# Form stores of a fused decoder block's MLP issued by SyncE between its weight loads, with fewer and earlier VectorE steps

## The chip, the cores and the metric

The kernel runs on one core of one Trainium2 chip. The metric is the device time of one launch in microseconds (us), lower is better. An engine here is one of TensorE (PE, with its weight loads PEld), VectorE (DVE), ScalarE (ACT), GpSimd (POOL) and SyncE (SP). Each runs its own list of instructions in order, and they wait for one another through semaphores. A suffix q in the profile (SPq, ACTq) marks what an engine's sequencer issues, DMAs above all.

## The reference

One decoder block on x of 512 tokens by 2048 features, in float32. First comes a mixer sub-layer (three parallel head groups and an output projection), then the channel sub-layer, which is the part that the change concerns:

```python
h = rms_norm(x, g_pre_mlp[l]) * (1.0 + scale2) + shift2
u = jax.nn.relu(h @ w_mlp_up[l])            # 2048 -> 8192
y = (u * u) @ w_mlp_down[l]                 # 8192 -> 2048
x = x + gate2 * rms_norm(y, g_post_mlp[l])
```

## The kernel before, in words

Up to about 985 us the kernel computes the mixer sub-layer. The rest is the MLP: the up projection to about 1703 us, then the down projection.

**Products.** Both projections use a form of Strassen's method on 2 by 2 blocks: seven products in place of eight, of sums of weight quarters (OP_A: A11, A12, S1, S4, S3, S2, A22) with sums of activation quarters (OP_B: B11, B21, T1, B22, T3, T2, T4). Every float32 operand is split in two, a rounded high part (w_hi) and the rest (w_lo), and each product is made of three matmul terms. The hidden width is cut into UNITS = 32 units. Each unit has OPS = 7 products, each of 24 matmuls of 256 columns. The units run in a loop of BLOCK = 4 per pass.

**The ring.** Operands sit in a ring of RING = 4 slots, so operand p + 4 is made after product p (place, operand). On ACT, `op_high` (L1740) waits until the product that used the slot is done and rounds the weights to w_hi. On DVE, `op_low` (L2408) then subtracts to get w_lo, and the PE's `product` waits for that. The sums S1, S3, S2, S4 are made by DVE in `weight_sum` (L2424, L2426, L2429, L2432), after products 2, 3, 4 and 5 of the unit ahead of their own.

**What follows a unit's products.** ACT copies product 0 out of PSUM (`first_product`, L1827). DVE combines the seven products into four quarters of u: `comb`, one instruction after product 1, five after product 5 (L2638 to L2645), one after product 6 (L2647). After product 0 of the next unit, ACT applies relu and square (`finish_unit`, L1800, L1804). DVE then forms T1 to T4 of the squared quarters (`form_sums`, L2438 to L2443, after product 1), ACT rounds seven forms to f_hi (`forms_high`, L1812, after product 2), DVE makes f_lo (`form_low`, L2452, after product 4), and ACT issues two stores of f_hi and f_lo, 896 KB each, to a DRAM tensor u2f (`store_forms`, L1820, after product 6). There is one f_hi and one f_lo buffer: `forms_high` of a unit waits until the stores of the unit before have landed (f_stored).

**The SP queue.** `load_unit` waits until the low parts of all operands of the units up to two before are made (op_lo), then issues four loads of 512 KB (L790). So the loads of unit U go out when DVE has made w_lo of operand 6 of unit U - 2, which is after product 2 of that unit. The down projection starts with `load_down` (L804) and with fourteen loads of forms from u2f (`load_first_form`, L817) of 1 MB each, in the same queue. ACT's issues are in a queue of their own (q10, SP's is q1).

The names that the change touches are SUM_AFTER, N_COMBS, COMB_OF, OP_BANK, FORMS, `comb_no`, `op_bank`, `form_sums`, `form_low`, `comb`, `after_product` on ACT and on DVE, `store_forms` on ACT and now on SP, and `dn_sum`.

Of the kernel before, what the change touches and what calls it, by code (L numbers as in the profile page):

```python
# [30 lines left out]
P = 128  # L31
# [3 lines left out]
TT = T // P  # L35
# [40 lines left out]
SUMS = ("S1", "S3", "S2", "S4")  # L76
T_SUMS = ("T1", "T3", "T2", "T4")
# [7 lines left out]
N_COMBS = 7  # L85
COMB_OF = (0, 1, 5, 6, 3, 2, 7)
COMB_AFTER_START = (13, 3, 8, 14, 6, 11, 7)
# [7 lines left out]
DN_COMB = (0, 1, 0, 2, 3, 5, 6)  # L95
# [3 lines left out]
FORMS = ("B11", "B22", "B21", "T1", "T2", "T3", "T4")  # L99
# [140 lines left out]
def build(nc, x, x_turned, columns_in, positions, pos_columns, w_mod_first, w_mod, w_in, w_key,  # L240
# [9 lines left out]
    u2f = nc.dram_tensor("u2f", (P, 2, OPS, UNITS, TOK), F32, kind="Internal").ap()  # L250
# [5 lines left out]
    with ExitStack() as ctx:  # L256
# [166 lines left out]
        U_B12, U_B11, U_B22, U_B21, U_T1, U_T2, U_T3, U_T4 = range(8)  # L423
# [114 lines left out]
        def comb_no(n, k, i):  # L538

            if at_start(i) and n < 2:  # L540
                return START_COMB[n][k - 1]
            return i * (BLOCK * N_COMBS) + (N_COMBS * n + k)

        def op_bank(n, m, i):

            b = START_BANK[n, m] if at_start(i) and n < 2 else m
            return psum[:, 4 * (1 - TURN_HALF) + b if b < 4 else 4 * TURN_HALF + b - 4, 0:TOK]
# [16 lines left out]
        ident_ready, cols_in, pos_in, x_landed = sem("ident_ready"), sem("cols_in"), sem("pos_in"), [sem(f"x_landed{t}") for t in range(TT)]  # L564
# [28 lines left out]
        exp_warm = sem("exp_warm")  # L593
# [87 lines left out]
        def _(sp):  # L681
# [203 lines left out]
        def _(pool):  # L885
# [3 lines left out]
            nc.gpsimd.affine_select(out=ident[:], in_=ident[:], compare_op=ALU.not_equal, fill=1.0, base=0,  # L889
                                    pattern=[[-1, P]], channel_multiplier=1).then_inc(ident_ready, 1)  # L890
# [114 lines left out]
        def _(pe):  # L1005
# [398 lines left out]
            def down(n, m, kb):  # L1404

                c, j = divmod(n, 2)
                first = isinstance(kb, int) and kb == 0
                p = dn_op(n, m, kb)
                pe.wait_ge(op_lo, p + 1)
                if n < 2:  # L1410
                    pe.wait_ge(form_landed[m][j], kb * 16 + 16)
                if j == 0 and first and c == 0:
                    if m == 0:
                        pe.wait_ge(p1_ready, UNITS)
                    elif DN_COMB[m]:
                        pe.wait_ge(comb_ready, N_COMBS * (UNITS - 1) + DN_COMB[m])
# [26 lines left out]
        def _(act):  # L1443
# [217 lines left out]
            nc.scalar.activation(stat[:, 0, 0:1], eps_c[:], ACT.Exp).then_inc(exp_warm, 1)  # L1661
# [133 lines left out]
            def finish_unit(n, i):  # L1795

                unit = i * BLOCK + n
                act.wait_ge(comb_ready, comb_no(n, N_COMBS, i))
# [5 lines left out]
                nc.scalar.activation(uf[:, 0:QUADS, :], u, ACT.Square).then_inc(u_sq_ready, 1)  # L1804

            def forms_high(n, i):

                unit = i * BLOCK + n
                act.wait_ge(f_formed, unit + 1)
                if not at_start(i) or n:  # L1810
                    act.wait_ge(f_stored, unit * 32)
                nc.scalar.activation(f_hi[:], uf[:, U_B11:, :], ACT.Copy).then_inc(f_hi_ready, 1)  # L1812

            def store_forms(n, i):

                unit = i * BLOCK + n
                act.wait_ge(f_lo_ready, unit + 1)
                act.wait_ge(f_hi_ready, unit + 1)
                for hl, part in enumerate((f_hi[:].bitcast(F32), f_lo[:])):
                    act.dma_start(u2f[:, hl, :, bass.ds(unit, 1), :], part.rearrange("p (f u) b -> p f u b", u=1)).then_inc(f_stored, 16)  # L1820
# [18 lines left out]
            def after_product(n, m, i, last=False):  # L1839
# [4 lines left out]
                if last and p >= BLOCK * OPS:  # L1844
                    dn_high(0, p - BLOCK * OPS, 0)
                else:
                    op_high(*operand(p, i), i)
                if at_start(i) and n == 2:
                    if m == 1:
                        forms_high(0, 0)  # L1850
                    if m == 3:
                        store_forms(0, 0)
# [5 lines left out]
                if at_start(i) and n < 2:  # L1858
                    return
                if m == 0:  # L1860
                    if at_start(i) and n == 3:
                        store_forms(1, 0)
                    finish_unit(n - 1, i)
                if m == 2:
                    forms_high(n - 1, i)
                if m == 6:
                    store_forms(n - 1, i)
# [8 lines left out]
            def after_down(n, m, kb, last=False):  # L1876
# [89 lines left out]
        def _(dve):  # L1966
# [467 lines left out]
            def form_sums(n, i):  # L2434
# [3 lines left out]
                V.tensor_tensor(uf[:, U_T1, :], uf[:, U_B12, :], uf[:, U_B11, :], ALU.subtract).then_inc(t_summed, 1)  # L2438
                V.tensor_tensor(uf[:, U_T3, :], uf[:, U_B22, :], uf[:, U_B12, :], ALU.subtract).then_inc(t_summed, 1)
                dve.wait_ge(t_summed, unit * 3 + 2)  # L2440
                V.tensor_tensor(uf[:, U_T2, :], uf[:, U_B22, :], uf[:, U_T1, :], ALU.subtract).then_inc(t_summed, 1)
                dve.wait_ge(t_summed, unit * 3 + 3)
                V.tensor_tensor(uf[:, U_T4, :], uf[:, U_B21, :], uf[:, U_T2, :], ALU.subtract).then_inc(f_formed, 1)  # L2443

            def form_low(n, i):
# [6 lines left out]
                V.tensor_tensor(f_lo[:], uf[:, U_B11:, :], f_hi[:].bitcast(F32), ALU.subtract).then_inc(f_lo_ready, 1)  # L2452
# [9 lines left out]
            def dn_sum(n, k, kb):  # L2462
# [13 lines left out]
                elif k == 1:  # L2476
                    V.tensor_tensor(a21, a11, a21, ALU.subtract).then_inc(s_ready, 1)
# [7 lines left out]
            def after_down(n, m, kb, last=False):  # L2485
# [8 lines left out]
                if isinstance(kb, int) and kb == 0 and n == 0:  # L2494
                    if m == 1:
                        form_sums(BLOCK - 1, UNITS // BLOCK - 1)
                    if m == 2:
# [125 lines left out]
            def comb(n, m, i):  # L2623
# [3 lines left out]
                if m == 1:  # L2627
# [7 lines left out]
                    V.tensor_tensor(u[:, U_B11, :], op_bank(n, 1, i), p1_t[n % 2][:], ALU.add).then_inc(comb_ready, 1)  # L2635
                if m == 5:
# [6 lines left out]
                    V.tensor_tensor(u[:, U_B22, :], op_bank(n, 2, i), u3_t[n % 2][:], ALU.add).then_inc(comb_ready, 1)  # L2643
                    dve.wait_ge(comb_ready, comb_no(n, 4, i))
                    V.tensor_tensor(u[:, U_B12, :], op_bank(n, 3, i), u4_t[:], ALU.add).then_inc(comb_ready, 1)  # L2645
                if m == 6:
                    V.tensor_tensor(u[:, U_B21, :], op_bank(n, 6, i), u3_t[n % 2][:], ALU.add).then_inc(comb_ready, 1)  # L2647

            def after_product(n, m, i, last=False):
# [8 lines left out]
                if last and n == BLOCK - 1:  # L2658
                    if 1 <= m <= 3:
                        dn_sum(0, m - 1, 0)  # L2660
                elif 2 <= m <= 5:
                    weight_sum(n + 1, m - 2, i)
                if at_start(i) and n == 2:
# [4 lines left out]
                    if m == 5:  # L2668
# [4 lines left out]
                if m == 1:  # L2673
                    form_sums(n - 1, i)
                if m == 4:
# [145 lines left out]
```

## Time and profile before

| what | us |
|---|---|
| median of 3 runs | 2410.03 (2402.64 to 2410.34) |
| the profiled execution's own time | 2410.08 |
| its span, first to last instruction | 2408.3 |
| PE busy in the span | 2234.0 (93%) |
| DVE busy | 1851.3 (77%) |
| ACT busy | 975.9 (41%) |

"Busy" is time in which an engine executes. A number in brackets behind a row of the timeline is the idle time of that engine just before, with what ended it. PEclk is the TensorE clock that the chip granted, 1.00 being 2.4 GHz and 0.50 being 1.2 GHz.

### The profile page before, as it was taken

The numbers are of one execution on the slowest core, as the hardware profiler recorded it, in microseconds if no ns is written. First come the engines' busy times: TensorE is split into PE (matmuls) and PEld (weight loads), VectorE is DVE, ScalarE is ACT, GpSimd is POOL, SyncE is SP. The second block draws the span as 40 slices with busy tenths as digits, with TensorE's granted clock in tenths as the row PEclk, the third lists the DMA queues.
The fourth block names the chain that finished last, engine by engine and source line by source line (L and its number), as shares of the span: only waits on it lengthen the run. The fifth ranks groups of instructions, "written<-read, shape, count | busy, mean of one in ns | idle before, by whom it ended". The sixth has DMA issues, their size and how long they took to land.

```text
span 2408.3 us, 39332 instructions
## 1 busy us (share of the span) xinstructions
PE 2234.0 (93%) x15364; PEld 1994.7 (83%) x15364; DVE 1851.3 (77%) x2156; ACT 975.9 (41%) x1201; POOL 472.7 (20%) x310
## 2 busy tenths in 40 slices
PE   5998999999999999888999999999699999999996
PEld 1556777887778788888998898899699999999996
DVE  6649984996557774988888888888677787778788
ACT  4334324222346322754454455445333333333442
POOL 6443243543445000000000000000000021212115
PEclk8999999999999999999999999999899999999998
DMA  8877664335633595245454454545943726527324
GB/s 312 344 283 255 234 238 108 96 108 177 205 101 107 204 335 161 97 152 177 174 181 176 170 192 163 185 174 191 356 150 143 308 105 240 198 106 307 148 106 158
DMA packets 180661, 459.10 MB, mean 191 GB/s; under 512 B 17712, under 2 KB 76720, under 8 KB 168368
## 3 DMA queue, kind: packets, MB, share of 16 engines
q1 hardware_dynamic: 117104, 389.60, 45.0%
q10 hardware_dynamic: 63424, 67.64, 8.2%
q8 instruction: 95, 1.56, 0.3%
q14 instruction: 38, 0.31, 0.0%
HBM read 381.42 MB, written 75.51 MB: 190 GB/s over the span
## 4 chain that ended last, share of the span: by engine, by line
PE 47%; DVE 25%; issue 12%; ACT 7%; DMA 6%; ACTq 1%; DVEq 0%; POOL 0%; SPq 0%; PEldq 0%
PE psum L1016 15%; PE psum L1018 14%; PE psum L1017 14%; ACT w_hi L1740 4%; DVE f_lo L2452 3%; DMA u2f<-f_lo 2%; DVE w_lo L2408 2%; DVE score L2145 2%; DVE top L2144 2%; DVE w_lo L2459 1%; DMA gate_slab<-in_w_mod 1%; ACT u_st L1800 1%; DVE acc_b L2005 1%; ACTq L1820 1%; PE psum L1081 1%
## 5 line engine op out<-in xcount | busy, mean ns | idle before, releaser
L982 POOL TENSOR_TENSOR y_half<-y_half,part 128x512 f32<-128x512 f32 x44 | 87.1, 1989 | 1483.6 <-DVE y_half L2514 1483.6
L1016 PE MATMUL psum<-T_parts,w_hi 128*128 128x256 f32 x1024 | 291.8, 285 | 46.2 <-DVE w_lo L2408 39.5
L934 POOL TENSOR_TENSOR w_lo<-raw,w_hi 128x1024 fp32r<-128x1024 f32 (+1 forms) x96 | 235.1, 2454 | 360.0 <-ACT w_hi L1454 360.0
L1016 PE MATMUL psum<-w_hi,T_parts 128*128 128x256 f32 x1024 | 290.0, 283 | 1.9 <-DVE w_lo L2459 1.7
L1018 PE MATMUL psum<-w_hi,T_parts 128*128 128x256 f32 x1024 | 288.4, 282 | 0.0
L1017 PE MATMUL psum<-T_parts,w_hi 128*128 128x256 f32 x1024 | 288.3, 282 | 0.0
L1018 PE MATMUL psum<-T_parts,w_lo 128*128 128x256 f32 x1024 | 288.2, 281 | 0.0
L1017 PE MATMUL psum<-w_lo,T_parts 128*128 128x256 f32 x1024 | 288.2, 281 | 0.0
L1454 ACT ACTIVATE w_hi<-raw 128x1024 fp32r<-128x1024 f32 (+1 forms) x128 | 129.6, 1016 | 355.0 <-PE psum L1018 263.0
L1016 PE MATMUL psum<-h_hi,w_hi 128*128 128x512 f32 (+1 forms) x592 | 239.6, 405 | 14.3 <-issue 9.9
L1016 PE MATMUL psum<-w_hi,B_parts 128*128 128x256 f32 x768 | 221.2, 288 | 26.0 <-DVE w_lo L2459 17.4
L1016 PE MATMUL psum<-B_parts,w_hi 128*128 128x256 f32 x768 | 219.8, 286 | 20.0 <-DVE w_lo L2408 17.3
L1016 PEld LDWEIGHTS psum<-T_parts,w_hi 128*128 128x128 f32 x1024 | 194.1, 190 | 52.8 <-DVE w_lo L2408 39.1
L1017 PE MATMUL psum<-h_lo,w_hi 128*128 128x512 f32 (+1 forms) x592 | 237.2, 401 | 0.0
L1018 PE MATMUL psum<-h_hi,w_lo 128*128 128x512 f32 (+1 forms) x592 | 236.7, 400 | 0.0
L1017 PE MATMUL psum<-w_lo,B_parts 128*128 128x256 f32 x768 | 219.3, 286 | 0.0
L1018 PE MATMUL psum<-w_hi,B_parts 128*128 128x256 f32 x768 | 219.3, 286 | 0.0
L1017 PE MATMUL psum<-B_parts,w_hi 128*128 128x256 f32 x768 | 216.4, 282 | 0.0
L1018 PE MATMUL psum<-B_parts,w_lo 128*128 128x256 f32 x768 | 216.4, 282 | 0.0
L1016 PEld LDWEIGHTS psum<-w_hi,T_parts 128*128 128x128 f32 x1024 | 191.9, 187 | 2.9 <-DVE w_lo L2459 2.5
L1017 PEld LDWEIGHTS psum<-T_parts,w_hi 128*128 128x128 f32 x1024 | 194.2, 190 | 0.0
L1018 PEld LDWEIGHTS psum<-T_parts,w_lo 128*128 128x128 f32 x1024 | 194.1, 190 | 0.0
(357 smaller groups left out, 5711.5 us busy)
## 6 DMA issues: line engine op xcount, KB each, us to landing
raw<-in_w_in SPq DMA_DIRECT2D x88, 512.0 KB, 5.8
mod_ring<-in_w_mod_first SPq DMA_DIRECT2D x32, 1024.0 KB, 8.8
mod_slab<-in_w_mod SPq DMA_DIRECT2D x32, 1024.0 KB, 5.5
raw<-in_w_up_units SPq DMA_DIRECT2D x64, 512.0 KB, 4.3
unit_odd<-in_w_up_units SPq DMA_DIRECT2D x64, 512.0 KB, 5.2
raw<-in_w_down_units SPq DMA_DIRECT2D x64, 512.0 KB, 5.4
unit_odd<-in_w_down_units SPq DMA_DIRECT2D x64, 512.0 KB, 5.3
T_parts<-u2f SPq DMA_DIRECT2D x32, 1024.0 KB, 13.8
```

The lines of the kernel that those rows point to most:

```text
L934: nc.gpsimd.tensor_tensor(w_lo[:, s % RING, :, 0:n], raw[:, s % RING, :, 0:n], w_hi[:, s % RING, :, 0:n].bitcast(F32), ALU.subtract).then_ ...
L982: nc.gpsimd.tensor_tensor(y, y, part[:], ALU.add).then_inc(y_pool, 1)
L1016: nc.tensor.matmul(o, a_hi, b_hi, start=first, stop=False)
L1017: nc.tensor.matmul(o, a_hi, b_lo, start=False, stop=False)
L1018: return nc.tensor.matmul(o, a_lo, b_hi, start=False, stop=last)
L1081: last = nc.tensor.matmul(o[32 * j:32 * j + 32, :], blk_part[:, part, :], steps[:, k % STEP_SLOTS, :], start=part == 0, stop=part == 2)
L1454: nc.scalar.activation(hi, r, ACT.Copy).then_inc(hi_ready, 1)
L1740: nc.scalar.activation(w_hi[:, p % RING, :, :], op_source(n, m, i), ACT.Copy).then_inc(op_hi, 1)
L2144: ch.link(V.max(top8[:], score[:, t, :]))
L2145: ch.link(V.match_replace(score[:, t, :], top8[:], score[:, t, :], TAKEN))
L2408: V.tensor_tensor(w_lo[:, p % RING, :, :], op_source(n, m, i), w_hi[:, p % RING, :, :].bitcast(F32), ALU.subtract).then_inc(op_lo, 1)
L2452: V.tensor_tensor(f_lo[:], uf[:, U_B11:, :], f_hi[:].bitcast(F32), ALU.subtract).then_inc(f_lo_ready, 1)
```

## The change

The stores of the forms of units 0 to 29 are issued by SP, each pair directly behind the weight loads of a later unit; those of units 30 and 31 stay with ACT. The sums of the weights are made after products 0, 1, 3, 4 in place of 2, 3, 4, 5. Form sums move to after product 2, `forms_high` to after product 4 and `form_low` to after product 6. Two pairs of combining instructions and one pair of form sums become one instruction each, for which banks and quarters are put in another order. T3 in the stored forms changes its sign, and S3 in `dn_sum` with it. Two semaphores that nobody waited for go. In the diff, ACT's `store_forms` and `forms_high` lose nothing but the changed slices.

```diff
+SUM_AFTER = (0, 1, 3, 4)
-N_COMBS = 7
-COMB_OF = (0, 1, 5, 6, 3, 2, 7)
+N_COMBS = 5
+COMB_OF = (0, 1, 4, 4, 3, 2, 5)
+OP_BANK = (0, 4, 2, 3, 1, 5, 6)
-DN_COMB = (0, 1, 0, 2, 3, 5, 6)
+DN_COMB = (None, 3, None, 2, 1, 4, 4)
-FORMS = ("B11", "B22", "B21", "T1", "T2", "T3", "T4")
+FORMS = ("B12", "T1", "T2", "T3", "T4", "B11", "B21", "B22")
...
@@ SP
+            def store_forms(unit):
+                sp.wait_ge(f_lo_ready, unit + 1)
+                for hl, part in enumerate((f_hi[:].bitcast(F32), f_lo[:])):
+                    sp.dma_start(u2f[:, hl, 1:, bass.ds(unit, 1), :], part.rearrange("p (f u) b -> p f u b", u=1)).then_inc(f_stored, 16)
...
             with sp.Fori(1, UNITS // BLOCK) as i:
                 for n in range(BLOCK):
                     load_unit(n, i)
+                    store_forms(i * BLOCK + (n - BLOCK))
 
             load_down(0, 0)
+            store_forms(UNITS - 4)
             sp.wait_ge(f_stored, 2 * 16 * DN_PAIRS)
             load_first_form(0, 0)
             load_first_form(1, 0)
             load_down(1, 0)
+            store_forms(UNITS - 3)
...
@@ ACT, after_product
-                if m == 2:
+                if last and n == BLOCK - 1:
+                    if m == 3:
+                        forms_high(n - 1, i)
+                    if m == 6:
+                        store_forms(n - 1, i)
+                elif m == 4:
                     forms_high(n - 1, i)
-                if m == 6:
-                    store_forms(n - 1, i)
...
@@ ACT, after_down of the first pass
-                    if m == 2:
+                    if m == 3:
                         forms_high(BLOCK - 1, UNITS // BLOCK - 1)
-                    if m == 3:
+                    if m == 4:
                         store_forms(BLOCK - 1, UNITS // BLOCK - 1)
...
@@ DVE, form_sums
-                V.tensor_tensor(uf[:, U_T1, :], uf[:, U_B12, :], uf[:, U_B11, :], ALU.subtract).then_inc(t_summed, 1)
-                V.tensor_tensor(uf[:, U_T3, :], uf[:, U_B22, :], uf[:, U_B12, :], ALU.subtract).then_inc(t_summed, 1)
+                V.tensor_tensor(sums, uf[:, U_B12:U_B12 + 1, :].to_broadcast([P, 2, TOK]), quarters, ALU.subtract).then_inc(t_summed, 1)
...
@@ DVE, comb, product 5
+                    V.tensor_tensor(u2_t[:], op_bank(n, 5, i), p1_t[n % 2][:], ALU.add).then_inc(comb_ready, 1)
+                    V.tensor_tensor(u34_t[:], op_banks(OP_BANK[4], 2), u2_row.to_broadcast([P, 2, TOK]), ALU.add).then_inc(comb_ready, 1)
+                    V.tensor_tensor(u[:, C_22:C_12 + 1, :], op_banks(OP_BANK[2], 2), u34_t[:], ALU.add).then_inc(comb_ready, 1)
...
@@ DVE, after_product
-                if last and n == BLOCK - 1:
-                    if 1 <= m <= 3:
-                        dn_sum(0, m - 1, 0)
-                elif 2 <= m <= 5:
-                    weight_sum(n + 1, m - 2, i)
+                if m in SUM_AFTER:
+                    k = SUM_AFTER.index(m)
+                    if not (last and n == BLOCK - 1):
+                        weight_sum(n + 1, k, i)
+                    elif k < N_SUMS - 1:
+                        dn_sum(0, k, 0)
...
-                if m == 1:
+                if m == 2:
                     form_sums(n - 1, i)
-                if m == 4:
+                if m == 6:
                     form_low(n - 1, i)
```

## Rows read from the trace of the kernel before

**Rows 1.** Busy us: PE, PEld, DVE, ACT, POOL, PEclk, DMA share, GB/s.
```profile
1054.00:1702.70 648.70, 594.12 (x4897) 581.95 (x4896) 550.01 (x674) 316.94 (x321) 0.00 (x0) 1.00 0.52 182
```
**Rows 2.** Waits in 1054 to 1703 us: waiter, awaited; total us, times, longest.
```profile
ACT w_hi L1740 <- DVE unit_odd L2432: 127.5, 15, 8.9
DVE w_lo L2408 <- ACT w_hi L1740: 67.0, 114, 2.3
PE psum L1016 <- DVE w_lo L2408: 54.6, 60, 2.3
```
**Rows 3.** SP's timeline, issues of weight loads: start, us, what.
```profile
1054.15 1.94 SPq L790 DMA_DIRECT2D raw<-in_w_up_units  x4
...
1281.93 1.91 SPq L790 DMA_DIRECT2D raw<-in_w_up_units  x4
1304.04 1.91 SPq L790 DMA_DIRECT2D unit_odd<-in_w_up_units  x4
...
1702.70 1.75 SPq L804 DMA_DIRECT2D unit_odd<-in_w_down_units  x4
```
**Rows 4.** ACT's timeline in one unit.
```profile
1294.16 1.06 ACT L1740 ACTIVATE w_hi<-unit_odd 128x1024 fp32r<-128x1024 f32 x1 [8.87 <-DVE unit_odd L2432]
1294.37 0.38 ACTq L1820 DMA_DIRECT2D u2f<-f_hi  x1
1294.91 0.46 ACTq L1820 DMA_DIRECT2D u2f<-f_lo  x1
...
1302.84 1.71 ACT L1812 ACTIVATE f_hi<-uf 128x1792 fp32r<-128x1792 f32 x1 [2.02 <-DVE uf L2443]
1304.45 1.99 ACT L1740 ACTIVATE w_hi<-raw 128x1024 fp32r<-128x1024 f32 x2
```
**Rows 5.** DVE's timeline in the same unit.
```profile
1287.98 2.02 DVE L2452 TENSOR_TENSOR f_lo<-uf,f_hi 128x1792 f32<-128x1792 f32 x1
1289.92 0.42 DVE L2638 TENSOR_TENSOR strassen<-psum,p_t 128x256 f32<-128x256 f32 x1
...
1291.70 1.22 DVE L2408 TENSOR_TENSOR w_lo<-s_tmp,w_hi 128x1024 fp32r<-128x1024 f32 x1
1292.83 1.22 DVE L2432 TENSOR_TENSOR unit_odd<-unit_odd 128x1024 f32<-128x1024 f32 x1
...
1302.64 1.22 DVE L2408 TENSOR_TENSOR w_lo<-unit_odd,w_hi 128x1024 fp32r<-128x1024 f32 x1
```
**Rows 6.** Busy time around one unit's stores, then its loads; last two columns DMA share, GB/s.
```profile
1295.25:1300.75 5.50, 5.05 (x43) 4.85 (x42) 3.71 (x4) 5.16 (x6) 0.00 (x0) 1.00 0.99 333
...
1304.04:1305.00 0.96, 0.96 (x11) 0.96 (x10) 0.95 (x1) 0.96 (x2) 0.00 (x0) 1.00 0.00 0
1305.00:1310.75 5.75, 5.75 (x50) 5.75 (x50) 5.22 (x5) 2.39 (x3) 0.00 (x0) 1.00 0.98 360
```
**Rows 7.** Stores in 1250 to 1400 us, all of L1820: issue to landing.
```profile
DMA to landing us min/median/max: 4.2/5.2/6.3
```
**Rows 8.** The turn to the down projection: ACT's waits for the stores, then PE's stall.
```profile
1711.12 0.38 ACTq L1820 DMA_DIRECT2D u2f<-f_hi  x1
...
1738.79 1.70 ACT L1812 ACTIVATE f_hi<-uf 128x1792 fp32r<-128x1792 f32 x1 [19.73 <-DMA u2f<-f_lo]
...
1744.93 0.58 PE L1016 MATMUL psum<-w_hi,B_parts 128*128 128x256 f32 x1 [15.40 <-DVE w_lo L2459]
```
**Rows 9.** Busy time in the turn, three of its stretches (PEclk third from last).
```profile
1728.00:1732.00 4.00, 1.53 (x13) 1.32 (x12) 0.00 (x0) 0.00 (x0) 0.00 (x0) 1.00 1.04 414
1732.00:1736.00 4.00, 0.00 (x0) 0.00 (x0) 0.00 (x0) 0.00 (x0) 0.00 (x0) 0.68 1.04 409
...
1748.00:1752.00 4.00, 4.00 (x26) 4.00 (x25) 2.85 (x3) 1.22 (x2) 0.00 (x0) 0.69 1.05 400
```
**Rows 10.** Down projection, a DVE instruction of 512 columns.
```profile
1760.17 0.68 DVE L2514 TENSOR_TENSOR part<-psum,part 128x512 f32<-128x512 f32 x1
```

More of the change, by code:

```diff
@@ L84 @@
 N_SUMS = 4
-N_COMBS = 7
-COMB_OF = (0, 1, 5, 6, 3, 2, 7)
-COMB_AFTER_START = (13, 3, 8, 14, 6, 11, 7)
+N_COMBS = 5
+START_COMBS = 14
+COMB_OF = (0, 1, 4, 4, 3, 2, 5)
+COMB_AFTER_START = (13, 6, 8, 14, 3, 11, 7)
+OP_BANK = (0, 4, 2, 3, 1, 5, 6)
 DN_KEYS = 4
@@ L249, in build @@
     gate_s = nc.dram_tensor("gate_s", (2, D), F32, kind="Internal").ap()
-    u2f = nc.dram_tensor("u2f", (P, 2, OPS, UNITS, TOK), F32, kind="Internal").ap()
+    u2f = nc.dram_tensor("u2f", (P, 2, len(FORMS), UNITS, TOK), F32, kind="Internal").ap()
     x1_s = nc.dram_tensor("x1_s", (P, TT, D), F32, kind="Internal").ap()
@@ L422, in build @@
         u_st = [at(kb, f"u_st{i}", [P, QUADS, TOK], F32) for i, kb in enumerate((0, 72))]
-        U_B12, U_B11, U_B22, U_B21, U_T1, U_T2, U_T3, U_T4 = range(8)
+        U_T1, U_T2, U_T3, U_T4, U_B11, U_B21, U_B22, U_B12 = range(8)
+        C_11, C_21, C_22, C_12 = range(QUADS)
+        u34_t = at(82, "u34", [P, 2, TOK], F32)
+        u2_row = u2_t[:].rearrange("p (a b) -> p a b", a=1)
         uf = at(148, "uf", [P, 8, TOK], F32)
@@ L541, in comb_no, with last_comb, op_banks @@
                 return START_COMB[n][k - 1]
-            return i * (BLOCK * N_COMBS) + (N_COMBS * n + k)
+            return i * (BLOCK * N_COMBS) + (START_COMBS + N_COMBS * (n - 2) + k)
+        def last_comb(n, i):
+            return comb_no(n, OPS if at_start(i) and n < 2 else N_COMBS, i)
+        def op_banks(b, n):
+            first = 4 * (1 - TURN_HALF) + b if b < 4 else 4 * TURN_HALF + b - 4
+            return psum[:, first:first + n, 0:TOK]
         def op_bank(n, m, i):
-            b = START_BANK[n, m] if at_start(i) and n < 2 else m
+            if at_start(i) and n < 2:
+                b = START_BANK[n, m]
+            else:
+                b = OP_BANK[m]
             return psum[:, 4 * (1 - TURN_HALF) + b if b < 4 else 4 * TURN_HALF + b - 4, 0:TOK]
@@ L563, in build @@
         dve_chain, act_chain, pool_chain = sem("dve_chain"), sem("act_chain"), sem("pool_chain")
-        ident_ready, cols_in, pos_in, x_landed = sem("ident_ready"), sem("cols_in"), sem("pos_in"), [sem(f"x_landed{t}") for t in range(TT)]
+        cols_in, pos_in, x_landed = sem("cols_in"), sem("pos_in"), [sem(f"x_landed{t}") for t in range(TT)]
         mod_landed, mod_step = [sem(f"mod_landed{i}") for i in range(2)], sem("mod_step")
@@ L592, in build @@
         row_done, row_ready = sem("row_done"), sem("row_ready")
-        exp_warm = sem("exp_warm")
         pv_done, o_ready, sq_ready, sq_used = sem("pv_done"), sem("o_ready"), sem("sq_ready"), sem("sq_used")
@@ L888, in _ @@
             ch.link(nc.gpsimd.memset(ident[:], 0.0))
-            nc.gpsimd.affine_select(out=ident[:], in_=ident[:], compare_op=ALU.not_equal, fill=1.0, base=0,
-                                    pattern=[[-1, P]], channel_multiplier=1).then_inc(ident_ready, 1)
+            ch.put(nc.gpsimd.affine_select(out=ident[:], in_=ident[:], compare_op=ALU.not_equal, fill=1.0, base=0,
+                                           pattern=[[-1, P]], channel_multiplier=1))
             row = start_row[0:1, :].rearrange("a (q b) -> a b q", q=4)
@@ L1415, in down @@
                     elif DN_COMB[m]:
-                        pe.wait_ge(comb_ready, N_COMBS * (UNITS - 1) + DN_COMB[m])
+                        pe.wait_ge(comb_ready, START_COMBS + N_COMBS * (UNITS - 3) + DN_COMB[m])
                 elif j == 0 and m == 0:
@@ L1660, in _ @@
             act.wait_ge(qk_hi, 4)
-            nc.scalar.activation(stat[:, 0, 0:1], eps_c[:], ACT.Exp).then_inc(exp_warm, 1)
+            ch.put(nc.scalar.activation(stat[:, 0, 0:1], eps_c[:], ACT.Exp))
             s = split_to(s, SG * 12 + 3)
@@ L1797, in finish_unit @@
                 unit = i * BLOCK + n
-                act.wait_ge(comb_ready, comb_no(n, N_COMBS, i))
+                act.wait_ge(comb_ready, last_comb(n, i))
                 u = u_of(n, i)[:]
@@ L1803, in finish_unit @@
                     act.wait_ge(f_lo_ready, unit)
-                nc.scalar.activation(uf[:, 0:QUADS, :], u, ACT.Square).then_inc(u_sq_ready, 1)
+                nc.scalar.activation(uf[:, U_B11:, :], u, ACT.Square).then_inc(u_sq_ready, 1)
             def forms_high(n, i):
@@ L1811, in forms_high @@
                     act.wait_ge(f_stored, unit * 32)
-                nc.scalar.activation(f_hi[:], uf[:, U_B11:, :], ACT.Copy).then_inc(f_hi_ready, 1)
+                nc.scalar.activation(f_hi[:], uf[:, 0:OPS, :], ACT.Copy).then_inc(f_hi_ready, 1)
             def store_forms(n, i):
@@ L1819, in store_forms @@
                 for hl, part in enumerate((f_hi[:].bitcast(F32), f_lo[:])):
-                    act.dma_start(u2f[:, hl, :, bass.ds(unit, 1), :], part.rearrange("p (f u) b -> p f u b", u=1)).then_inc(f_stored, 16)
+                    act.dma_start(u2f[:, hl, 1:, bass.ds(unit, 1), :], part.rearrange("p (f u) b -> p f u b", u=1)).then_inc(f_stored, 16)
             def first_product(n, i):
@@ L1847, in after_product @@
                     op_high(*operand(p, i), i)
+                if at_start(i) and n < 2:
+                    return
                 if at_start(i) and n == 2:
@@ L1851, in after_product @@
                     if m == 3:
-                        store_forms(0, 0)
-                    if m == 4:
                         finish_unit(1, 0)
-                    if m == 6:
+                    if m == 5:
                         forms_high(1, 0)
                     return
-                if at_start(i) and n < 2:
-                    return
                 if m == 0:
-                    if at_start(i) and n == 3:
-                        store_forms(1, 0)
                     finish_unit(n - 1, i)
-                if m == 2:
+                if last and n == BLOCK - 1:
[4 more added lines that the diff above has]
+                elif m == 4:
                     forms_high(n - 1, i)
-                if m == 6:
-                    store_forms(n - 1, i)
             def y_squares(c, t):
@@ L2437, in form_sums @@
                 dve.wait_ge(u_sq_ready, unit + 1)
-                V.tensor_tensor(uf[:, U_T1, :], uf[:, U_B12, :], uf[:, U_B11, :], ALU.subtract).then_inc(t_summed, 1)
-                V.tensor_tensor(uf[:, U_T3, :], uf[:, U_B22, :], uf[:, U_B12, :], ALU.subtract).then_inc(t_summed, 1)
-                dve.wait_ge(t_summed, unit * 3 + 2)
+                quarters = uf[:, U_B11:, :].rearrange("p (a b) c -> p a b c", b=2)[:, :, 0, :]
+                sums = uf[:, U_T1:U_T4 + 1, :].rearrange("p (a b) c -> p a b c", b=2)[:, :, 0, :]
+                V.tensor_tensor(sums, uf[:, U_B12:U_B12 + 1, :].to_broadcast([P, 2, TOK]), quarters, ALU.subtract).then_inc(t_summed, 1)
+                dve.wait_ge(t_summed, unit * 2 + 1)
                 V.tensor_tensor(uf[:, U_T2, :], uf[:, U_B22, :], uf[:, U_T1, :], ALU.subtract).then_inc(t_summed, 1)
-                dve.wait_ge(t_summed, unit * 3 + 3)
+                dve.wait_ge(t_summed, unit * 2 + 2)
                 V.tensor_tensor(uf[:, U_T4, :], uf[:, U_B21, :], uf[:, U_T2, :], ALU.subtract).then_inc(f_formed, 1)
@@ L2451, in form_low @@
                     dve.wait_ge(f_stored, unit * 32)
-                V.tensor_tensor(f_lo[:], uf[:, U_B11:, :], f_hi[:].bitcast(F32), ALU.subtract).then_inc(f_lo_ready, 1)
+                V.tensor_tensor(f_lo[:], uf[:, 0:OPS, :], f_hi[:].bitcast(F32), ALU.subtract).then_inc(f_lo_ready, 1)
             def dn_low(n, m, kb):
@@ L2476, in dn_sum @@
                 elif k == 1:
-                    V.tensor_tensor(a21, a11, a21, ALU.subtract).then_inc(s_ready, 1)
+                    V.tensor_tensor(a21, a21, a11, ALU.subtract).then_inc(s_ready, 1)
                 elif k == 2:
@@ L2496, in after_down @@
                         form_sums(BLOCK - 1, UNITS // BLOCK - 1)
-                    if m == 2:
+                    if m == 3:
                         form_low(BLOCK - 1, UNITS // BLOCK - 1)
@@ L2634, in comb @@
                         dve.wait_ge(u_sq_ready, i * BLOCK + n)
-                    V.tensor_tensor(u[:, U_B11, :], op_bank(n, 1, i), p1_t[n % 2][:], ALU.add).then_inc(comb_ready, 1)
-                if m == 5:
+                    V.tensor_tensor(u[:, C_11, :], op_bank(n, 1, i), p1_t[n % 2][:], ALU.add).then_inc(comb_ready, 1)
+                if m == 5 and at_start(i) and n < 2:
                     dve.wait_ge(comb_ready, comb_no(n, 2, i) - 1)
@@ L2642, in comb @@
                     dve.wait_ge(comb_ready, comb_no(n, 3, i))
-                    V.tensor_tensor(u[:, U_B22, :], op_bank(n, 2, i), u3_t[n % 2][:], ALU.add).then_inc(comb_ready, 1)
+                    V.tensor_tensor(u[:, C_22, :], op_bank(n, 2, i), u3_t[n % 2][:], ALU.add).then_inc(comb_ready, 1)
                     dve.wait_ge(comb_ready, comb_no(n, 4, i))
-                    V.tensor_tensor(u[:, U_B12, :], op_bank(n, 3, i), u4_t[:], ALU.add).then_inc(comb_ready, 1)
-                if m == 6:
-                    V.tensor_tensor(u[:, U_B21, :], op_bank(n, 6, i), u3_t[n % 2][:], ALU.add).then_inc(comb_ready, 1)
+                    V.tensor_tensor(u[:, C_12, :], op_bank(n, 3, i), u4_t[:], ALU.add).then_inc(comb_ready, 1)
+                elif m == 5:
+                    dve.wait_ge(comb_ready, comb_no(n, 1, i))
+                    V.tensor_tensor(u2_t[:], op_bank(n, 5, i), p1_t[n % 2][:], ALU.add).then_inc(comb_ready, 1)
+                    dve.wait_ge(comb_ready, comb_no(n, 2, i))
+                    V.tensor_tensor(u34_t[:], op_banks(OP_BANK[4], 2), u2_row.to_broadcast([P, 2, TOK]), ALU.add).then_inc(comb_ready, 1)
+                    dve.wait_ge(comb_ready, comb_no(n, 3, i))
+                    V.tensor_tensor(u[:, C_22:C_12 + 1, :], op_banks(OP_BANK[2], 2), u34_t[:], ALU.add).then_inc(comb_ready, 1)
+                if m == 6 and at_start(i) and n < 2:
+                    V.tensor_tensor(u[:, C_21, :], op_bank(n, 6, i), u3_t[n % 2][:], ALU.add).then_inc(comb_ready, 1)
+                elif m == 6:
+                    V.tensor_tensor(u[:, C_21, :], op_bank(n, 6, i), u34_t[:, 0, :], ALU.add).then_inc(comb_ready, 1)
             def after_product(n, m, i, last=False):
@@ L2667, in after_product @@
                         form_low(0, 0)
-                    if m == 5:
+                    if m == 4:
                         form_sums(1, 0)
@@ L2672, in after_product @@
                     return
-                if m == 1:
+                if last and n == BLOCK - 1:
+                    if m == 1:
+                        form_sums(n - 1, i)
+                    if m == 5:
+                        form_low(n - 1, i)
+                    return
+                if m == 2:
                     form_sums(n - 1, i)
-                if m == 4:
+                if m == 6:
                     form_low(n - 1, i)
```

## The prediction

> **What bounds the kernel now.** I read the page for the shares, then busy time by stretch, the waits of the up projection, and the timelines of SP, ACT and DVE over one unit. PE is the engine that matters. In the steady part of the up projection it is busy 594.12 of 648.70 us [rows 1], so 54.6 us is all that better feeding can give there, and the waits name one cause for it: PE waits for w_lo, 60 times, 54.6 us [rows 2]. SP issues a unit's loads every 22.1 us (1281.93 to 1304.04); 29 such periods lie between 1054.15 and 1702.70, 648.55 us, 22.36 on average [rows 3].
>
> Why w_lo is late stands in the timelines. DVE makes S4 (L2432) at 1292.83 only, behind f_lo, five combining steps and one w_lo [rows 5]. ACT has waited 8.87 us for it [rows 4], and then DVE waits for ACT, 67.0 us in all [rows 2]. The two engines hand one operand back and forth, although DVE works only 550.01 of 648.70 us [rows 1].
>
> **What the change saves.** Per unit:
> - Two pairs of combining steps and one pair of form sums are merged. The five combining steps of 256 columns run from 1289.92 to 1291.70, 0.36 us each; one of 512 columns takes 0.68 [rows 5, 10]. Two against one is 0.72 against 0.68 at most: some 0.1 to 0.3 us a unit for all three, on DVE.
> - S4 is made after product 4 instead of 5, and f_lo goes behind the late operands. ACT's wait of 8.87 us goes, and with it most of DVE's wait for ACT. If nothing else held them, DVE's 550 us (19.0 a unit) would fit under PE's 594 and PE would set the pace: up to 54.6 us less.
> - ACT loses two DMA issues, 0.38 + 0.46 us [rows 4]. ACT is idle half the time, so this is worth nothing by itself.
>
> The other order of quarters and banks, the signs and the dropped semaphores cost nothing: same instructions, same bytes (the stores write seven forms as before). The start changes by steps of that size, within 3 us either way.
>
> **What the change adds: a loop through the SP queue.** f_hi and f_lo exist once. `forms_high` of the next unit waits until both stores have landed. Before, ACT issued them at 1294.37 and `forms_high` ran at 1302.84, 8.5 us later, enough for a store that lands 6.3 us after its own issue [rows 4, 7]. Now the stores stand in SP's list behind `load_unit`, which waits for DVE's w_lo of operand 6 (end D, made after product 2). `forms_high` is wanted after product 4, and ACT, which works in order, can't make the w_hi of S1 before it. So I add up how long after D the stores have landed (L), and how long after that landing the next D comes.
>
> L: from the end of w_lo (1302.64 + 1.22 = 1303.86) to the first issue at 1304.04, 0.18 us [rows 3, 5]. From there 6.71 us until 1310.75, when the four loads (2.1 MB) are through, with the DMA engines 98% busy at 360 GB/s from 1305.00 on. Then the stores, 5.50 us at 99% [rows 6]. Then 0.45 us from the end of the data (1300.75) to the landing (1294.91 + 6.3 = 1301.2) [rows 4, 6, 7]. **L = 12.8 us.** Both transfers fill the DMA engines, and where loads and stores run together in the turn the total is 400 to 414 GB/s [rows 9]: they don't hide each other. At 410 GB/s for all 3.93 MB, L would be 0.18 + 0.96 + 9.6 + 0.45 = 11.2, the lower bound. Upper bound: as summed plus a gap of 1 us between loads and stores, 13.8. I take 12.8, since its rows are this unit's own.
>
> From the landing to the next D: f_hi, 1.61 us until ACT's next start; w_hi, 1.05, and 0.04 of hand-over [rows 4]. Then DVE in the new order without a wait, each 1024-column step counting 1.14 us (1291.70 to 1292.83, start to next start): w_lo of S1 1.14, comb 0.36, w_lo of S4 1.14, f_lo 1.94, w_lo of S3 1.14, sum 1.14, comb 0.36, w_lo of S2 1.14, sum 1.14, w_lo of A22 1.22 to its end: 10.7 [rows 5]. ACT's own items (relu, square, five w_hi of about 1 us) stay ahead of that. **Sum 13.4 us.**
>
> The period is then 12.8 + 13.4 = 26.2 us, against 22.1. PE needs 594.12 / 29 = 20.5 at most [rows 1], so it isn't what decides; it stands still some 6 us a unit, at product 2, where the w_lo of S1 is missing. The slack of the four slots is in this sum: between D and the blocked operand DVE has 8 us of other work (form sums, two w_lo, two sums, the combining), and after it 7 us of nothing.
>
> 29 periods at 26.2 are 760; the first is about 1.5 shorter, as there `forms_high` stands one product later. 758.3 - 648.6 = **110 us more** [rows 3].
>
> **The turn.** Before, the store of unit 30 was issued at 1711.12, 8.4 us after the last load_down, shared the DMA engines with the form loads and landed only near 1738.8, 27.6 us later; ACT stood still for it 19.73 us and PE 15.40 [rows 8]. Now the store of unit 29 goes first in SP's queue and unit 30's `forms_high` waits for it: 12.8 us, then 8.8 of ACT and DVE work (f_hi, w_hi, w_lo, combining, w_lo, f_lo). So the store of unit 30 goes out 21.5 us after load_down in place of 8.4, into a queue still full, and lands some 13 us later than before. Against that PE now has one product more in hand before it stalls (`forms_high` moved by one), 3 us. **10 us more**, with bounds of 0 and 25.
>
> By the Trainium skill (DMA: Bandwidth & Descriptors, Issuing engines are not separate DMA queues) the engine that issues makes no difference but for sequencer time, as all share the same 16 DMA engines. By that alone the move would save ACT's 0.84 us and the time would be the faster rival's below. The trace agrees as far as the bandwidth goes, one total of about 410 GB/s; what counts here is when the issue comes and what stands before it.
>
> The same page (Queues, rings and completion order) says that SP and ACT each have a ring of their own on every DMA engine and that a ring is consumed in order. By that the stores cannot pass the loads ahead of them, which is the sum that I took. No row of the kernel before has both behind one another in one queue.
>
> **Sum.** 2410.1 + 110 + 10 = **2530 us**, against the profiled execution's 2410.08, which is the runs' median to 0.1.
>
> **Rivals.**
> 1. Faster. The stores land in time and the ping-pong is gone. Decisive is L: with L below 8.7 (22.1 - 13.4) the period is shorter than before, with 7.1 PE sets it. All of it would give 2410 - 55 = 2355. For it: the stores alone need only 0.54 + 6.3 = 6.8 us from first issue [rows 4, 7]. Against: they are issued behind 2.1 MB of loads at the same moment. Chance 0.07.
> 2. About as before: L near 8.7, as if stores overtook the loads in part. 2405 to 2415. Against: the 410 GB/s total. Chance 0.03.
> 3. TensorE's clock. After PE stopped near 1730 the granted clock fell towards its lower level of 1.2 GHz (0.68 on average from 1732 to 1736) and was still 0.69 on average from 1748 to 1752, so it came back to 2.4 GHz some 5 or 6 us after PE's restart at 1744.93 [rows 8, 9]. Stalls of 6 us may do this in each unit: about 3 us of PE work, covered, since comb needs product 5 some 11 us later than PE has it. If the clock stayed low all through, a unit would need 2 x 20.5 = 41 us of PE and the end would be near 2410 + 29 x 18.6 = 2950. Chance 0.03.
> 4. The loop is there but shorter, L at 11.2 and no loss in the turn: 29 x 1.6 + 10 = 56 less, 2474. Between this and 2500, chance 0.10.
>
> The forecast itself (2500 to 2565) has 0.77. A measurement of this kernel tells 0.3% (7 us) from no change. Slower by more 0.90, within 0.03, faster 0.07. The range, 2490 to 2565, leaves out rivals 1 to 3 and the low end of 4.
>
> **What would show it.** In the profile after, SP's issues of weight loads come every 26 us; in the waits "ACT f_hi <- DMA u2f" stands at the top with about 28 waits of some 12 us; DVE waits about 7 us a unit for ACT before the w_lo of S1; PE stalls once a unit, at product 2, for about 6 us or less with a lower clock; ACT's wait for L2432 is gone. Wrong: periods of 20 to 22 us, or stores that land under 9 us after the first load's issue. If the period is right and the total isn't, the turn was mis-sized.

## The result and the profile after

The changed kernel takes 2563.82 us (median of 4 runs, 2557.11 to 2566.51) against 2410.12 before; the ratio is 1.064, 95% interval 1.061 to 1.067. The profiled execution took 2566.51 us, with a span of 2564.7.

First SP's timeline of the changed kernel: start, duration, what. It answers to [rows 3].

```profile
1055.85 1.94 SPq L807 DMA_DIRECT2D raw<-in_w_up_units  x4
...
1411.19 1.97 SPq L807 DMA_DIRECT2D unit_odd<-in_w_up_units  x4
1413.42 0.41 SPq L819 DMA_DIRECT2D u2f<-f_hi  x1
1414.01 0.42 SPq L819 DMA_DIRECT2D u2f<-f_lo  x1
1438.16 1.98 SPq L807 DMA_DIRECT2D raw<-in_w_up_units  x4
...
1847.81 1.78 SPq L827 DMA_DIRECT2D unit_odd<-in_w_down_units  x4
```

From the loads of unit 4 to load_down(1) there were 648.55 us before. Now there are 1847.81 - 1055.85 = 791.96 us for the same 29 periods: 27.31 us each in place of 22.36. That is 143.4 of the 156.4 us by which the span grew. Ahead of it the start has 1055.85 - 1054.15 = 1.7 us more, behind it the rest has 716.9 us against 705.6, 11.3 more.

The waits of the changed kernel, 1056 to 1848 us (waiter, awaited; total, times, longest), against [rows 2]:

```profile
ACT f_hi L1838 <- DMA u2f<-f_lo: 326.3, 29, 12.9
DVE w_lo L2433 <- ACT w_hi L1766: 241.1, 29, 9.3
PE psum L1042 <- DVE w_lo L2433: 148.0, 30, 6.8
```

This is one chain, once a unit: ACT stands before f_hi until the stores have landed (11.3 us on average), DVE stands before the w_lo of S1 for ACT (8.3), PE for DVE (4.9). ACT's wait for L2432, 8.9 us a time before, has gone from the list. One unit shows the chain; the changed kernel's timelines of ACT, then DVE, then PE:

```profile
1412.44 1.06 ACT L1766 ACTIVATE w_hi<-raw 128x1024 fp32r<-128x1024 f32 x1 [1.79 <-PE psum L1044]
1424.68 1.70 ACT L1838 ACTIVATE f_hi<-uf 128x1792 fp32r<-128x1792 f32 x1 [11.17 <-DMA u2f<-f_lo]
1426.28 1.04 ACT L1766 ACTIVATE w_hi<-s_tmp 128x1024 fp32r<-128x1024 f32 x1
```
```profile
1409.79 1.22 DVE L2433 TENSOR_TENSOR w_lo<-unit_odd,w_hi 128x1024 fp32r<-128x1024 f32 x1
...
1418.56 0.69 DVE L2678 TENSOR_TENSOR u_st<-psum,u 128x512 f32<-128x512 f32 x1
1427.35 1.23 DVE L2433 TENSOR_TENSOR w_lo<-s_tmp,w_hi 128x1024 fp32r<-128x1024 f32 x1 [8.10 <-ACT w_hi L1766]
...
1436.77 1.22 DVE L2433 TENSOR_TENSOR w_lo<-raw,w_hi 128x1024 fp32r<-128x1024 f32 x1
```
```profile
1428.71 0.57 PE L1042 MATMUL psum<-T_parts,w_hi 128*128 128x256 f32 x1 [4.91 <-DVE w_lo L2433]
```

The w_lo of operand 6 ends at 1409.79 + 1.22 = 1411.01, which is D. The loads go out at 1411.19, the stores behind them, and f_hi starts at 1424.68: L is 13.67 us. The next D is 1436.77 + 1.22 = 1437.99, 13.31 us after the start of f_hi. Together 26.98 us in this unit. Over the stretch the second part hardly moves, 13.30 to 13.32 us in 26 of the units. L does: it lies between 13.6 and 14.9 us and is 14.0 on average.

What the DMA engines did in between, by stretch (last three columns: PEclk, DMA share, GB/s):

```profile
1412.20:1415.50 3.30, 3.30 (x30) 3.30 (x29) 3.20 (x4) 1.06 (x1) 0.00 (x0) 1.00 1.04 339
1415.50:1418.50 3.00, 3.00 (x27) 3.00 (x27) 2.86 (x4) 0.00 (x0) 0.00 (x0) 1.00 0.94 249
1418.50:1424.00 5.50, 5.30 (x45) 5.09 (x43) 0.72 (x2) 0.00 (x0) 0.00 (x0) 1.00 1.04 372
1424.70:1438.16 13.46, 9.45 (x62) 9.46 (x63) 10.81 (x11) 9.74 (x10) 0.00 (x0) 0.75 0.00 0
1428.70:1432.00 3.30, 3.29 (x15) 3.30 (x16) 3.30 (x4) 1.73 (x2) 0.00 (x0) 0.50 0.00 0
1055.85:1847.81 791.96, 643.95 (x4860) 637.97 (x4859) 540.52 (x585) 316.72 (x321) 0.00 (x0) 0.88 0.45 147
```

They are busy without a gap from 1412.2 to 1424, and then do nothing at all until the next trigger: the transfers of a unit and the compute that needs them take turns. In the middle, where loads end and stores begin, 249 GB/s is moved, less than on either side. The mean granted clock of TensorE in the whole stretch is 0.88, against 1.00 before [rows 1]: after the stall of this unit, from 1428.70 to 1432.00, it is 0.50 (1.2 GHz). PE's busy time grows by 50 us (643.95 against 594.12) for the same products.

### The profile page after: what moved, and what is told of

It reads as the page before. It is cut to its first block, busy times and chain, and to the rows that moved or that the text cites. A ratio compares the mean times of both kernels' runs of the same rounds, so it can differ in the third digit from the quotient of the medians.

```text
span 2564.7 us, 39313 instructions
## 1 busy us (share of the span) xinstructions
PE 2291.5 (89%) x15364; PEld 2057.6 (80%) x15364; DVE 1841.6 (72%) x2064; ACT 976.5 (38%) x1201; POOL 471.6 (18%) x310
## 4 chain that ended last, share of the span: by engine, by line
PE 24%; DMA 13%; DVE 12%; issue 7%; SPq 3%; ACT 2%; DVEq 0%; ACTq 0%
DMA u2f<-f_lo 13%; PE psum L1042 8%; PE psum L1044 8%; PE psum L1043 8%; DVE w_lo L2433 5%; DVE f_lo L2478 2%; SPq L807 2%; ACT w_hi L1766 1%; DVE w_lo L2485 1%; DVE unit_odd L2451 1%; DVE raw L2451 1%; SPq L819 1%; ACT w_hi L1863 0%; DVE B_raw L2647 0%; DVE T_parts L2631 0%
## 5 line engine op out<-in xcount | busy, mean ns | idle before, releaser
L1042 PE MATMUL psum<-T_parts,w_hi 128*128 128x256 f32 x1024 | 321.4, 314 | 151.8 <-DVE w_lo L2433 144.2
L1042 PEld LDWEIGHTS psum<-T_parts,w_hi 128*128 128x128 f32 x1024 | 223.4, 218 | 158.1 <-issue 151.5
L1043 PE MATMUL psum<-T_parts,w_hi 128*128 128x256 f32 x1024 | 315.4, 308 | 0.0
L1044 PE MATMUL psum<-T_parts,w_lo 128*128 128x256 f32 x1024 | 314.1, 307 | 0.0
L1043 PEld LDWEIGHTS psum<-T_parts,w_hi 128*128 128x128 f32 x1024 | 224.0, 219 | 0.0
L1044 PEld LDWEIGHTS psum<-T_parts,w_lo 128*128 128x128 f32 x1024 | 222.6, 217 | 0.0
L2433 DVE TENSOR_TENSOR w_lo<-s_tmp,w_hi 128x1024 fp32r<-128x1024 f32 x32 | 39.2, 1225 | 238.1 <-ACT w_hi L1766 238.1
```

The source lines that it names most:

```text
L1042: nc.tensor.matmul(o, a_hi, b_hi, start=first, stop=False)
L1043: nc.tensor.matmul(o, a_hi, b_lo, start=False, stop=False)
L1044: return nc.tensor.matmul(o, a_lo, b_hi, start=False, stop=last)
L2433: V.tensor_tensor(w_lo[:, p % RING, :, :], op_source(n, m, i), w_hi[:, p % RING, :, :].bitcast(F32), ALU.subtract).then_inc(op_lo, 1)
```

## The experiments

Each time stands beside the kernel before on the same chip (2404.9 us in the first four, 2406.3 in the last four).

**1. SP's stores ahead of the loads.** If what costs is the place in SP's list, then it is enough to turn two lines round.

```diff
                 for n in range(BLOCK):
-                    load_unit(n, i)
                     store_forms(i * BLOCK + (n - BLOCK))
+                    load_unit(n, i)
 
-            load_down(0, 0)
             store_forms(UNITS - 4)
+            load_down(0, 0)
+            store_forms(UNITS - 3)
...
             load_down(1, 0)
-            store_forms(UNITS - 3)
```

> The changed kernel, with each pair of stores still issued by SP but ahead of load_unit, so that SP waits for f_lo alone. Loop theory (the stores land late because they are issued with, and behind, the weight loads): stores go out when f_lo is made and land some 7 us later, forms_high never waits, PE sets the pace at 20.5 to 20.8 us a unit in place of 27.3: 29 x 6.6 = 190 us less than the changed kernel, and the turn gives back most of its 11 us: about 2360 us, below the kernel before. Rival 'SP as issuer is slow': 2530 to 2570, the waits for the stores stay. Rival 'the new order on DVE and ACT is slow by itself': the waits for the stores go, but the time stays well above 2410.

Measured: 2331.38 us, ratio 0.968 (0.964 to 0.971). Two of its issues in SP's timeline, 28 periods apart, then its waits from 1056 to 1700 us:

```profile
1074.53 2.83 SPq L807 DMA_DIRECT2D unit_odd<-in_w_up_units  x4
...
1635.07 1.78 SPq L827 DMA_DIRECT2D unit_odd<-in_w_down_units  x4
```
```profile
ACT w_hi L1766 <- PE psum L1044: 184.0, 132, 1.8
ACT p_t L1853 <- PE psum L1044: 47.7, 26, 1.9
ACT f_hi L1838 <- DMA u2f<-f_lo: 24.9, 3, 16.2
```
```profile
1084.00:1644.00 560.00, 560.00 (x4669) 560.00 (x4668) 527.26 (x560) 311.78 (x306) 0.00 (x0) 1.00 0.57 200
```

The period is 560.54 / 28 = 20.02 us. ACT now waits for PE, 158 times, and only 3 waits for stores are left. PE is busy without a gap (the last row, busy time as in [rows 1]), so PE sets the pace. SP issues these stores too and they carry the same bytes, so neither the issuer nor the bytes cost the 232 us between the two kernels. I had expected 2360. PE's need was taken as 20.5 us, its busy time by 29, and is 20.0, which is 14 of the 29 us that the run is faster than that. The rest was not traced.

**2. The stores back with ACT.**

```diff
                 for n in range(BLOCK):
                     load_unit(n, i)
-                    store_forms(i * BLOCK + (n - BLOCK))
 
             load_down(0, 0)
-            store_forms(UNITS - 4)
...
             load_down(1, 0)
-            store_forms(UNITS - 3)
...
@@ ACT, after_product, unit 2 of the start
                     if m == 3:
+                        store_forms(0, 0)
                         finish_unit(1, 0)
...
@@ ACT, after_product
+                if m == 1:
+                    store_forms(n - 2, i)
```

> The changed kernel, with the stores of units 0 to 29 issued by ACT again, after product 1 of the second unit behind theirs (f_lo is ready then). Loop theory: landed before forms_high three products later, PE sets the pace: 2350 to 2370 us, within 0.5% of the run with SP's stores ahead of the loads. Rival 'SP as issuer is slow': 2350 to 2370 here, but the SP run well above it. Rival 'the new order on DVE and ACT is slow by itself': above 2410 here too.

Measured: 2335.37 us, 0.971 (0.968 to 0.974), below the 2350 to 2370 expected. The same as run 1 within the intervals. The new order on DVE and ACT is good for 3%, with either issuer.

**3, 4. The stores behind two loads, and behind one.** The shown edit is for two; for one, `k == 1`.

```diff
@@ load_unit
-                for qd in (Q21, Q22, Q11, Q12):
+                for k, qd in enumerate((Q21, Q22, Q11, Q12)):
+                    if k == 2 and not at_start(i):
+                        store_forms(i * BLOCK + (n - BLOCK))
                     load_quad(n, qd, i)
...
                 for n in range(BLOCK):
                     load_unit(n, i)
-                    store_forms(i * BLOCK + (n - BLOCK))
```

> The changed kernel, with SP's two stores behind two of a unit's four loads instead of behind all four (in the loop over units; the last two pairs stay where they were). Loop theory: two loads of 512 KB less ahead of the stores, 2.9 us (half of 5.75 us), so the period falls from 27.3 to 24.4 us and the time by 28 x 2.9 = 81 us: about 2483 us (2465 to 2500). Rival 'a fixed cost of stores on SP' or 'the order on DVE': no change, 2564. Rival 'the DMA engines share between loads and stores, so order in the queue is of no use': little change, above 2540.

> The same with SP's stores behind one of the four loads. Loop theory: three loads less ahead of the stores, 4.3 us, period 23.0 us, 28 x 4.3 = 120 us less: about 2444 us (2420 to 2465), still above the kernel before. Rivals as for the run with two loads ahead.

Measured: 2482.34 us (1.032, 1.030 to 1.035) behind two, 2446.91 (1.017, 1.015 to 1.020) behind one. Expected were 2483 and 2444. With the changed kernel's ratio on this chip's 2404.9 (2559), 4, 2 and 1 loads ahead of the stores give 2559, 2482 and 2447: 38 us of launch for each load between four and two, 35 for the next. Over some 28 units that is 1.38 and 1.27 us a load; a load's share of the 5.75 us in [rows 6] is 1.44.

From one load ahead to none (run 1) the launch gets another 116 us shorter, far more than a load's share. Run 1 changes two things: no load stands ahead of the stores, and the stores no longer stand behind the loads' wait for w_lo. No run takes these apart. As an estimate: the period behind one load is (1695.62 - 1066.75) / 27 = 23.3 us in SP's timeline of run 4, and without that load it would be about 22.0, still 2 us above PE's 20.0. So of the 7.3 us by which the period of the changed kernel exceeds run 1's, some 5 us would be transfer and 2 the wait.

**5. The other part alone: the kernel before with the earlier sums.**

```diff
+SUM_AFTER = (0, 1, 3, 4)
...
-                if last and n == BLOCK - 1:
-                    if 1 <= m <= 3:
-                        dn_sum(0, m - 1, 0)
-                elif 2 <= m <= 5:
-                    weight_sum(n + 1, m - 2, i)
+                if m in SUM_AFTER:
+                    k = SUM_AFTER.index(m)
+                    if not (last and n == BLOCK - 1):
+                        weight_sum(n + 1, k, i)
+                    elif k < N_SUMS - 1:
+                        dn_sum(0, k, 0)
```

> The kernel before with one part of the change alone: the weight sums made after products 0, 1, 3, 4 in place of 2, 3, 4, 5. If the ping-pong over S4 was what held PE back before: ACT's waits for L2432 go, the period falls from 22.4 to 20.0 to 20.8 us and the time to 2345 to 2375 us. Rival 'it is the merged steps and the later f_lo that help': little change, 2395 to 2410.

Measured: 2357.18 us, 0.980 (0.978 to 0.982). One of its wait rows, 1060 to 1650 us:

```profile
ACT w_hi L1741 <- DVE raw L2433: 42.6, 14, 3.2
```

The wait for S4 is shortened from 8.9 to 3.2 us at its longest; it was expected to go. The rest of the gain, from 0.980 to the 0.971 and 0.968 of runs 2 and 1, lies in the other edits together (merged steps, f_lo last, ACT's stores later); they weren't tried apart.

**6. The kernel before with SP's stores behind the loads and nothing else.**

```diff
                 for n in range(BLOCK):
                     load_unit(n, i)
+                    store_forms(i * BLOCK + (n - BLOCK))
 
             load_down(0, 0)
+            store_forms(UNITS - 4)
...
             load_down(1, 0)
+            store_forms(UNITS - 3)
...
@@ ACT, after_product
-                if m == 6:
+                if m == 6 and last and n == BLOCK - 1:
                     store_forms(n - 1, i)
```

(`store_forms` on SP is the one of the change; ACT's other two calls of it go.)

> The kernel before with the other part alone: the stores of units 0 to 29 issued by SP behind the loads, all else as before. Loop theory: there forms_high is asked for after product 2, right where the loads go out, so the whole way round counts: 13.6 us to the landing, then 23.1 us from the start of f_hi to the end of the w_lo of operand 6 of the next unit (1280.74 to 1303.86 in the trace before). Period 36.7 in place of 22.4 us: 29 x 14.4 = 418 us more, about 2825 us (2770 to 2860). Rival 'about the same price as in the change' (a fixed cost of stores on SP of some 5 to 7 us a unit): 2550 to 2620.

Measured: 2815.43 us, 1.169 (1.167 to 1.172). Two of its issues in SP's timeline, 28 periods apart:

```profile
1074.35 1.97 SPq L790 DMA_DIRECT2D unit_odd<-in_w_up_units  x4
...
2101.77 1.78 SPq L810 DMA_DIRECT2D unit_odd<-in_w_down_units  x4
```

The period is 1027.42 / 28 = 36.69 us; 36.7 was worked out ahead, from 13.6 us of L and 23.1 of way back. That it fits so closely is partly luck, since both terms were off and cancel. One unit of this run, from the timelines of SP, then ACT, then DVE:

```profile
1917.28 1.98 SPq L790 DMA_DIRECT2D raw<-in_w_up_units  x4
```
```profile
1930.69 1.70 ACT L1821 ACTIVATE f_hi<-uf 128x1792 fp32r<-128x1792 f32 x1 [16.64 <-DMA u2f<-f_lo]
```
```profile
1952.13 1.22 DVE L2413 TENSOR_TENSOR w_lo<-unit_odd,w_hi 128x1024 fp32r<-128x1024 f32 x1
```

The way back is 1952.13 + 1.22 - 1930.69 = 22.66 us, and nearly the same in every unit, while L is 14.0 on average, as in the changed kernel. The price of the same two issues is 409 us here and 232 in the change's order. It isn't a fixed cost: it is the way round the loop less the period without it (36.69 less 22.36 here, 27.31 less 20.02 there).

**7. The changed kernel with `forms_high` one product later.**

```diff
-                elif m == 4:
+                elif m == 5:
                     forms_high(n - 1, i)
```

> The changed kernel with forms_high asked for after product 5 in place of 4 (and nothing else; the last two units as they are). Loop theory: the w_lo of S1 and a combining step leave the way from the landing back to the loads, 13.3 us becomes 11.8, the period 25.8 in place of 27.3: 28 x 1.5 = 42 us less, about 2522 us (2505 to 2540). Rival 'only the transfer counts': 2564, no change.

Measured: 2519.05 us, 1.048 (1.045 to 1.050), which is 0.0167 x 2406 = 40 us less than the changed kernel by the two ratios. The other half of the loop, from the landing back to the loads, counts as the first half does: the w_lo and the combining step taken out of it are saved in each unit. In the trace the way back is 11.84 us in place of 13.31, with L again at 14.0.

**8. The turn.** Run 1 with one more wait on SP, so that unit 30's store doesn't share the DMA engines with the second seven form loads.

```diff
+            sp.wait_ge(f_stored, 2 * 16 * (UNITS - 1))
             for m in range(OPS):
                 load_first_form(m, 1)
```

> The run with SP's stores ahead of the loads (2331 us), and in the turn to the down projection SP waits, before the second seven form loads, until the store of unit 30 has landed. There that store took 27 us beside 12 MB of form loads and PE stood still 11.9 and 4.2 us. Queue theory: with 5 MB beside it the store lands near 17 us sooner, the first stall goes and a short one of some 3 us stays: about 2319 us (2312 to 2327). Rival 'the form loads themselves are what the turn waits for': no gain or a loss, 2331 to 2345.

Measured: 2336.88 us, 0.971 (0.968 to 0.974), no gain over run 1. ACT's timeline in the turn, then PE's:

```profile
1633.38 0.41 ACTq L1847 DMA_DIRECT2D u2f<-f_hi  x1
...
1651.95 1.70 ACT L1839 ACTIVATE f_hi<-uf 128x1792 fp32r<-128x1792 f32 x1 [7.37 <-DMA u2f<-f_lo]
...
1683.45 0.60 ACT L1910 ACTIVATE part<-psum 128x512 f32<-128x512 f32 x1 [23.31 <-DMA u2f<-f_lo]
```
```profile
1686.31 0.58 PE L1043 MATMUL psum<-w_hi,T_parts 128*128 128x256 f32 x1 [15.85 <-DVE w_lo L2486]
```

The store of unit 30 did land sooner, 18.6 us after its issue instead of 27. But the store of unit 31 then met the held-back form loads, ACT waited 23.31 us for it before it could copy the first down product, and PE stood still 15.85 us there. The stall only moved to the next store.

## Why the prediction was right

It said 2530 (2490 to 2565), slower. Measured: 2564, 1 us inside the upper edge of the range, and the interval of the ratio (1.061 to 1.067, or 2557 to 2572) reaches over that edge. The mechanism was right; that the range held is in part luck. The step that was mis-sized is L.

- **The loop.** Right, and shown by more than one run: it goes when the stores stand ahead of the loads (run 1), it shortens with each load fewer (runs 3, 4) and with a step fewer on the way back (run 7), and it is longer where the way back is longer (run 6).
- **L, from D to the landing.** Predicted 12.8 us, with bounds of 11.2 and 13.8. Measured 13.67 in the unit shown and 14.0 on average, above the upper bound. I had added two transfers as each ran alone, 5.75 and 5.50 us. In the unit shown they take 11.8 to 11.9 together (1412.2 to 1424.0 and a little), with the rate down to 249 GB/s where they meet; the rest is some tenths at the start and the end. Why L is 14 us and more in other units was not traced. The error of 1.2 us in each of 29 units is nearly the whole difference in the loop: 29 x 27.31 = 792 against 758, 34 us.
- **The way back.** Predicted 13.4, measured 13.31. This sum, of durations from the trace before put in the order of the new code, needed no correction. For run 6 the way back was read off the trace before as 23.1 and came out at 22.66; why it is shorter there was not traced.
- **PE.** It stalls once a unit before the product with S1, as forecast, 4.9 us in place of some 6: its products after a stall run at the lower clock and fill a part of the gap. That much of the third rival, a clock that falls in each unit and is covered, came true. The condition of its price of 2950, a clock that stays low all through, wasn't met: the mean is 0.88. In the chain, nobody waits for PE but ACT, by about 2 us at most, before it would stand before f_hi anyway.
- **The turn.** Predicted 10 us, measured 11.3. The store of unit 30 went out 23.7 us after load_down (1871.46 less 1847.81), predicted 21.5, and landed near 1898.5, 27.1 us later. Counted from load_down, that is 50.7 us in place of 36.1, 14.6 later, predicted 13. ACT's timeline, then PE's:

```profile
1871.46 0.41 ACTq L1846 DMA_DIRECT2D u2f<-f_hi  x1
...
1898.53 1.70 ACT L1838 ACTIVATE f_hi<-uf 128x1792 fp32r<-128x1792 f32 x1 [18.16 <-DMA u2f<-f_lo]
```
```profile
1867.79 0.55 PE L1042 MATMUL psum<-w_hi,B_parts 128*128 128x256 f32 x1 [10.69 <-DVE u L2676]
...
1905.88 0.58 PE L1042 MATMUL psum<-w_hi,B_parts 128*128 128x256 f32 x1 [15.14 <-DVE w_lo L2485]
```

  The second stall is that of [rows 8]. The first is new: the down projection's second product waits for the last unit's combining steps, which stand behind unit 30's late f_hi. It lies within the 21.5 us of the sum, but I had not named it. I had the loss in a longer wait for unit 30's store; in fact that stall stays as it was (15.14 against 15.40) and the new one of 10.69 is nearly the whole 11.3. The size was close, the place of the stall was not.

- **What the change would have saved.** 55 us were seen as the most that feeding PE could give (2355). Run 1 gives 74 (2404.9 to 2331.4). Dividing PE's busy time of 594 us by 29 set the floor 0.5 us a unit too high; 29 x 20.02 is 581, 68 less than 648.55. Matmuls start every 0.12 us but are recorded as 0.28 us long, so each of the 60 stalls ends in a tail of 0.16 us that counts as busy: an estimate of 9.6 of the 13 us too much. The weight loads' busy time in the same row, 581.95, would have given the right floor.
- **Rival 1, faster,** failed on its condition: L would have had to be below 8.7 (9.0 by the mean period of 22.36, which the prediction has but doesn't use there). Once the stores stand ahead of the loads, f_hi waits for them 3 times only, and the rival's time comes out and more.
- **The rule that the issuing engine makes no difference but for sequencer time** (the Trainium skill, DMA: Bandwidth & Descriptors, Issuing engines are not separate DMA queues) agrees with runs 1 and 2, 0.968 and 0.971. The place in the issuer's list is another matter: 1.064 with the same issuer and bytes.

## What to carry to other kernels

A DMA put behind another one's wait inherits that wait and the transfer as well: look for who needs its landing, and walk the loop from trigger to landing and back to the trigger. If that sum is above what the bound engine needs, the loop is the period, whatever the engines' shares say; the slack of a ring of buffers is in that sum already and isn't to be taken off again. Two DMA streams that together filled half of the time [rows 1] cost nothing while they started at different moments of a unit; here they were started together and the second landed late, and putting the one that is waited for first (here two lines) makes the same kernel 9% faster.

## What the runs showed that I had not expected

- Loads from DRAM followed at once by stores to it, in one queue: 339 GB/s, then 249 where they meet, then 372. The two transfers took longer back to back than the sum of each alone, in the unit shown by some 0.6 us in 11.3.
- A TensorE stall of about 5 us in each unit of 27 us brings the mean granted clock from 1.00 to 0.88 and adds 50 us to PE's busy time. It costs nothing here, as PE isn't what the loop waits for; PE's busy share (89%) says nothing of it.
- The price of the two moved DMA issues was 232 us in one order of the same work and 409 us in another.
